# First weight unit and tokens loaded in three alternating pieces, in a one-core decoder step

## What was changed

The tokens and weight unit 0 are loaded in three pieces each (k-tiles 0-1, 2-3 and 4-7), in turn. TensorE takes chunks 0 and 1 piece by piece, with both banks open, and makes the sums of squares after chunk 0's last piece and before chunk 1's. It makes 8 products of ones instead of 13. Some semaphores are merged elsewhere, with the same order of waits (not shown).

```diff
+X_PIECES = [0, 2, 4, 8]
...
-        x_in = [sem("x_in0"), sem("x_in1")]
+        x_in = [sem("x_in0"), sem("x_in1"), sem("x_in2")]
+        first_in = [sem("first_in0"), sem("first_in1")]
...
             def load_x(a):
-                sp.dma_start(xT[:, 4 * a:4 * a + 4, :],
-                             x_t[512 * a:512 * a + 512, :].rearrange("(k p) t -> p k t", p=P)).then_inc(x_in[a], 16)
+                k, end = X_PIECES[a], X_PIECES[a + 1]
+                sp.dma_start(xT[:, k:end, :],
+                             x_t[P * k:P * end, :].rearrange("(k p) t -> p k t", p=P)).then_inc(x_in[a], 16)
+
+            def load_first_unit(a, signal):
+                k, end = X_PIECES[a], X_PIECES[a + 1]
+                sp.dma_start(slot[0].rearrange("p (k c) -> p k c", k=KT)[:, k:end, :], unit_src(0)[:, k:end, :]
+                             ).then_inc(signal, 16)
...
-            for u in range(U_KC):
+            load_x(0)
+            load_first_unit(0, first_in[0])
+            load_x(1)
+            load_first_unit(1, first_in[1])
+            load_x(2)
+            load_first_unit(2, ring_in[0])
+            for u in range(1, U_KC):
...
-                if u < 2:
-                    load_x(u)
                 load_unit(u)
...
+            act_e.wait_ge(x_in[0], 16)
             for half in range(2):
-                act_e.wait_ge(x_in[half], 16)
+                act_e.wait_ge(x_in[half + 1], 16)
                 a.activation(sq[0][:, 4 * half:4 * half + 4, :], xT[:, 4 * half:4 * half + 4, :],
                              ACT.Square).then_inc(sq_done, 1)
...
             for half in range(2):
-                dve.wait_ge(x_in[half], 16)
-                for k in range(4 * half, 4 * half + 4):
-                    gain(C_MIX, xT, hT, k)
+                for piece in range(2 * half, half + 2):
+                    dve.wait_ge(x_in[piece], 16)
+                    for k in range(X_PIECES[piece], X_PIECES[piece + 1]):
+                        gain(C_MIX, xT, hT, k)
                 dve.wait_ge(sq_done, half + 1)
...
             pe.wait_ge(pool_step, 2)
-            for n in range(13):
+            for n in range(8):
                 t.matmul(ps[7][:, 0:P], ones, ones, start=True, stop=True)
-            w_in_chunks(0)
+
+            def first_unit(c, piece):
+                w = slot[0].rearrange("p (k c) -> p k c", k=KT)
+                for k in range(X_PIECES[piece], X_PIECES[piece + 1]):
+                    if c == 0:
+                        pe.wait_ge(h_done, k + 1)
+                    last = t.matmul(ps[c][:, 0:T], w[:, k, c * P:(c + 1) * P], hT[:, k, :], start=(k == 0), stop=(k == KT - 1))
+                return last
+
+            for piece in range(2):
+                pe.wait_ge(first_in[piece], 16)
+                first_unit(0, piece)
+                first_unit(1, piece)
+            pe.wait_ge(ring_in[0], 16)
+            first_unit(0, 2).then_inc(proj, 1)
             pe.wait_ge(consts, 1)
             for half in range(2):
                 pe.wait_ge(sq_sum, half + 1)
                 last = t.matmul(ps[7][:, 0:T], ones, sq[0][:, 4 * half, :], start=(half == 0), stop=(half == 1))
             last.then_inc(ss_done, 1)
-            w_in_chunks(1, 2, 3, 4, 5, 6, 7, 8)
+            first_unit(1, 2).then_inc(proj, 1)
+            w_in_chunks(2, 3, 4, 5, 6, 7, 8)
```

More of the change, by code:

```diff
@@ L287, in hybrid_decoder_step @@
         w_upper_done, w_split, o_split, mem_split, x_split = map(sem, "w_upper_done w_split o_split mem_split x_split".split())
-        tok_ps, tok_done, fg_done, ln_done, scan_done, ex_in, ex_done, q2_done, k2_done, qk1_done = map(
-            sem, "tok_ps tok_done fg_done ln_done scan_done ex_in ex_done q2_done k2_done qk1_done".split())
+        tok_ps, tok_done, fg_done, ln_done, scan_done, ex_in, ex_done, q2_done, qk_done = map(
+            sem, "tok_ps tok_done fg_done ln_done scan_done ex_in ex_done q2_done qk_done".split())
         sp_zero, sc_ps, sc_done, upd_ps, chain_done, o_ps, o_done, os_ps, os_done = map(
@@ L299, in hybrid_decoder_step @@
             sem, "km_ps km_done q_ev qm_zero qm_done".split())
-        p_score, p_max, p_exp, p_done, s_max, s_exp, sp_done = map(
-            sem, "p_score p_max p_exp p_done s_max s_exp sp_done".split())
+        p_score, p_max, p_exp, p_done, s_soft, s_exp = map(
+            sem, "p_score p_max p_exp p_done s_soft s_exp".split())
         pt_ps, pt_done_a, pt_done_v, pv_ps, o_upper_done, o_lower_done = map(
@@ L308, in hybrid_decoder_step @@
             sem, "y_ps y_ev xc_done rsq_done rsq_sum rss_ps yrs_done r_rows_done rs_ps rs_done chosen_done gates_done".split())
-        pos_ps, gt_ps, most_done, b1_sub, b1_split, h_hi, h_rest, h_mid, h_split = map(
-            sem, "pos_ps gt_ps most_done b1_sub b1_split h_hi h_rest h_mid h_split".split())
+        choice_ps, most_done, b1_sub, b1_split, h_hi, h_rest, h_mid, h_split = map(
+            sem, "choice_ps most_done b1_sub b1_split h_hi h_rest h_mid h_split".split())
         oh_done, sel_done, selg_done, selgt_ps, selgt_done, xg_ps, xg_done_lo, xg_done_hi = map(
@@ L552, in _ @@
             pool.dma_start(st_f.rearrange("p (b v) -> p b v", v=P), s0.rearrange("n k v -> k n v")).then_inc(st_in, 16)
-            pool.wait_ge(qk1_done, 2)
+            pool.wait_ge(qk_done, 3)
             pool.memset(sc_p, 0.0).then_inc(sp_zero, 1)
@@ L773, in _ @@
             prompt_exp(0)
-            act_e.wait_ge(s_max, 1)
+            act_e.wait_ge(s_soft, 1)
             a.activation(pr_s, ps[7][:, 0:MEM], ACT.Exp, bias=snm, scale=X_SCALE, accum_out=ssm).then_inc(s_exp, 1)
@@ L872, in _ @@
                 middle_rows(n)
-            act_e.wait_ge(gt_ps, 1)
+            act_e.wait_ge(choice_ps, 3)
             act_e.wait_ge(selgt_zero, 1)
@@ L1034, in _ @@
             dve.wait_ge(ex_done, 3)
-            v.tensor_tensor(k2, pf, ex[0], ALU.mult).then_inc(k2_done, 1)
+            v.tensor_tensor(k2, pf, ex[0], ALU.mult).then_inc(qk_done, 1)
             evac(12)
@@ L1065, in _ @@
             dve.wait_ge(ex_done, 5)
-            v.tensor_tensor(q1, pq, ex[1], ALU.mult).then_inc(qk1_done, 1)
+            v.tensor_tensor(q1, pq, ex[1], ALU.mult).then_inc(qk_done, 1)
             dve.wait_ge(ex_done, 6)
-            v.tensor_tensor(k1, pf, ex[0], ALU.mult).then_inc(qk1_done, 1)
+            v.tensor_tensor(k1, pf, ex[0], ALU.mult).then_inc(qk_done, 1)
             evac(17)
@@ L1214, in _ @@
             link(v.tensor_reduce(smx, ps[7][:, 0:MEM], AX, ALU.max))
-            v.tensor_scalar(snm, smx, -X_SCALE, None, ALU.mult).then_inc(s_max, 1)
+            v.tensor_scalar(snm, smx, -X_SCALE, None, ALU.mult).then_inc(s_soft, 1)
             dve.wait_ge(s_exp, 1)
             link(v.reciprocal(srn, ssm))
-            v.tensor_scalar(pr_s, pr_s, srn, None, ALU.mult).then_inc(sp_done, 1)
+            v.tensor_scalar(pr_s, pr_s, srn, None, ALU.mult).then_inc(s_soft, 1)
             prompt_max(1)
@@ L1328, in _ @@
             dve.wait_ge(chosen_done, 1)
-            dve.wait_ge(pos_ps, 1)
+            dve.wait_ge(choice_ps, 1)
             pos = ps[6][:, 0:TT * NE].rearrange("p (t e) -> p t e", t=TT)
@@ L1356, in _ @@
             pick_bias(0, 0)
-            dve.wait_ge(pos_ps, 2)
+            dve.wait_ge(choice_ps, 2)
             link(v.tensor_reduce(most, ps[7][:, P - NE:P], AX, ALU.max))
@@ L1555, in _ @@
             w_in_chunks(14, 15, 16)
-            pe.wait_ge(k2_done, 1)
+            pe.wait_ge(qk_done, 1)
             token_major(k2, 2 * TT, True)
@@ L1560, in _ @@
             pe.wait_ge(std_done, 2)
-            pe.wait_ge(qk1_done, 2)
+            pe.wait_ge(qk_done, 3)
             for tt in range(2):
@@ L1710, in _ @@
             prompt_scores(2)
-            pe.wait_ge(sp_done, 1)
+            pe.wait_ge(s_soft, 2)
             for mt in range(2):
@@ L1820, in _ @@
                     last = t.matmul(ps[6][:, tt * NE:(tt + 1) * NE], w, c, start=(s == 0), stop=(s == tt))
-            last.then_inc(pos_ps, 1)
+            last.then_inc(choice_ps, 1)
             for s in range(TT):
@@ L1855, in _ @@
                 last = t.transpose(ps[7][0:NE, tt * P:(tt + 1) * P], gates[:, tt, :], ident)
-            last.then_inc(gt_ps, 1)
+            last.then_inc(choice_ps, 1)
             pe.wait_ge(y_ev, TT + 1)
```

## The program it belongs to

```python
def rms_norm(x, g):
    xf = x.astype(jnp.float32)
    y = xf * lax.rsqrt(jnp.mean(xf * xf, axis=-1, keepdims=True) + EPS)
    return (y * g.astype(jnp.float32)).astype(x.dtype)

def token_mixer(h, S0, lb, w_in, w_out, ...):        # h = rms_norm(x, norm_mix_g), 288 tokens x 1024
    p = h @ w_in                                     # 1024 x 3072
    q, f, i, g, u, v = jnp.split(p, [...], axis=-1)
    ...                                              # recurrence and spatial gating
    y = jnp.concatenate([o_a, o_b], axis=-1) @ w_out

def decoder_layer(x, ...):
    y, S_fin, vn = token_mixer(rms_norm(x, norm_mix_g), ...)
    x = x + y
    x = x + cross_attention(rms_norm(x, norm_x_g), mem_k, mem_v, w_xq, w_xo)
    x = x + moe_ffn(rms_norm(x, norm_ffn_g), w_router, b_router, w1, b1, w2, b2)   # top 4 of 32 experts
```

## Where the time went without the edit

| | before |
|---|---|
| median of 3 runs (range) | 1226.23 us (1225.77 to 1228.7) |
| profiled execution, span | 1222.9 us |
| TensorE (PE) busy | 1153.7 us (94%) |
| VectorE (DVE), ScalarE (ACT) busy | 428.5 us (35%), 240.6 us (20%) |
| DMA, over the span | 466.62 MB, mean 382 GB/s |
| chain that ended last, by engine | PE 59%, DMA 33%, DVE 4%, ACT 3% |

### One profiled run, no edit

One profiled execution on the slowest core, in us unless ns is written; L12 is line 12 of the kernel. 1 busy time (PEld: TensorE's weight loads), 2 busy tenths in 40 slices (PEclk: granted clock), 3 DMA queues, 4 the chain that ended last, 5 costly groups with the idle time before them and its releaser, 6 DMA issues.

```text
span 1222.9 us, 16919 instructions
## 1 busy us (share of the span) xinstructions
PE 1153.7 (94%) x6826; PEld 593.7 (49%) x6826; DVE 428.5 (35%) x857; ACT 240.6 (20%) x364; POOL 70.6 (6%) x107
## 2 busy tenths in 40 slices
PE   9999999999999999999999999999999999999996
PEld 7998899796343434333333333333333333333332
DVE  6798766466232212212222222121212122121214
ACT  4753343353011110100110011000110100010002
POOL 5302001142000000000000000000000000000000
PEclk9999999999999999999999999999999999999999
DMA  9465599998899999999999999999999999999994
GB/s 316 153 207 183 169 361 343 372 330 316 351 427 428 427 427 428 428 429 428 429 428 429 429 428 429 429 428 429 429 428 429 428 429 428 429 428 428 429 428 170
DMA packets 80186, 466.62 MB, mean 382 GB/s; under 512 B 4432, under 2 KB 51056, under 8 KB 55472
## 3 DMA queue, kind: packets, MB, share of 16 engines
q1 hardware_dynamic: 73248, 455.36, 91.0%
q0 software_dynamic: 1504, 6.13, 1.6%
q10 hardware_dynamic: 5392, 4.54, 1.2%
HBM read 460.32 MB, written 5.70 MB: 381 GB/s over the span
## 4 chain that ended last, share of the span: by engine, by line
PE 59%; DMA 33%; DVE 4%; ACT 3%; issue 1%; SPq 0%; ACTq 0%; DVEq 0%
DMA ring<-w 31%; PE bank L1897 21%; PE bank L1936 12%; PE bank L1523 7%; PE bank L1864 5%; PE bank L1835 3%; PE bank L1483 2%; PE bank L1661 2%; DMA ring<-w_in 2%; PE bank L1921 1%; DVE split L966 1%; ACT rest L886 1%; ACT split L633 1%; DMA ring<-w_xo 1%; PE bank L1891 1%
## 5 line engine op out<-in xcount | busy, mean ns | idle before, releaser
L1897 PE MATMUL bank<-ring,rest 128*64 128x512 f32 x2032 | 454.2, 595 | 35.0 <-DMA ring<-w 25.1
L1897 PEld LDWEIGHTS bank<-ring,rest 128*64 128x64 f32 x2032 | 145.2, 136 | 313.5 <-issue 260.0
L1936 PE MATMUL bank<-ring,rest 128*64 128x512 f32 x1024 | 226.8, 595 | 16.4 <-ACT rest L886 16.4
L1407 DVE TENSOR_SCALAR rest<-bank 128x512 f32<-128x512 f32 x32 | 22.1, 692 | 526.0 <-PE bank L1897 526.0
L1523 PE MATMUL bank<-split 128*128 128x288 f32 x896 | 144.8, 297 | 0.2 <-DVE split L1184 0.2
L1936 PEld LDWEIGHTS bank<-ring,rest 128*64 128x64 f32 x1024 | 70.8, 137 | 151.0 <-issue 127.8
L1523 PEld LDWEIGHTS bank<-split 128*128 128x128 f32 x896 | 128.5, 188 | 1.5 <-issue 0.6
L882 ACT ACTIVATE rest<-rest 128x512 f32<-128x512 f32 x32 | 20.2, 630 | 499.5 <-DVE rest L1407 499.5
L1864 PE MATMUL bank<-rest 128*128 128x512 f32 (+1 forms) x204 | 97.6, 607 | 1.3 <-ACT rest L894 1.3
L1351 DVE SCALAR_TENSOR_TENSOR rest<-bank,rest 128x128 f32<-128x128 f32 x132 | 37.0, 343 | 163.9 <-PE bank L1836 163.9
L894 ACT COPY rest<-bank 64x512 f32<-64x512 f32 x64 | 37.1, 580 | 224.7 <-PE bank L1936 223.9
(11 more groups left out here) (310 smaller groups left out, 795.6 us busy)
## 6 DMA issues: line engine op xcount, KB each, us to landing
ring<-w SPq DMA_DIRECT2D x191, 2048.0 KB, 32.2
ring<-w_in SPq DMA_DIRECT2D x12, 1024.0 KB, 7.7
ring<-k_t SPq DMA_DIRECT2D x8, 1024.0 KB, 12.7
ring<-v_c SPq DMA_DIRECT2D x8, 1024.0 KB, 7.6
ring<-w_xk SPq DMA_DIRECT2D x4, 1024.0 KB, 5.2
ring<-w_xv SPq DMA_DIRECT2D x4, 1024.0 KB, 7.0
ring<-w_out SPq DMA_DIRECT2D x4, 1024.0 KB, 7.9
ring<-w_xq SPq DMA_DIRECT2D x4, 1024.0 KB, 13.0
```

What stands on the lines that cost most here:

```text
L1897: last = t.matmul(out, slots[:, k, :], w[q], start=False, stop=(k == KT - 1))
L1936: last = t.matmul(ps[2][CAP * ds:CAP * ds + CAP, :], actT[:, at:at + CAP], w[:, b, 512 * ds:512 * ds + 512], start=(a == 0 and b == 0), st ...
```

## Timing with the edit

Run time stayed within half a per cent, up by 0.3%.

| | before | after |
|---|---|---|
| median (range), 20 runs each | 1225.75 us (1223.07 to 1228.7) | 1228.78 us (1225.97 to 1236.24) |
| ratio to before, 95% interval | | 1.003 (1.0021 to 1.004) |
| profiled execution, span | 1222.9 us | 1229.6 us |
| mean granted clock of TensorE in that execution | 0.997 | 0.993 |

The change made the kernel 0.3% slower, some 3 us. The profiled executions stand 6.7 us apart. The one of after, 1231.34 us among the timed runs, lies in their upper part: nine of the 20 runs had a mean granted clock of 0.993 or 0.994 and took 1229.3 us or more, the eleven others had 0.995 to 0.997 and took 1225.97 to 1228.9 us.

The account below looks back on a forecast made before the run. The first 18 us were taken as bound by landing, then TensorE; expert weights' transfers end the chain. Of 2.4 us gained at chunk 1, 1.5 reach the end: 1226.2 - 1.5 = 1224.7 us, range 1222.6 to 1227.2.

Parts of the forecast that it names:

- the sum: Start of the kernel to its end: chunk 1 ends 2.4 us earlier, of which an estimated 1.5 us reach the end.
- an earlier start carries through whole: Expert weights' transfers at the span's other end: each starts when TensorE frees a slot, so an earlier start carries through whole.
- off the path: Warm-up before chunk 0: eight products in place of 13 end near 4.9 us, when the first piece lands, costing nothing.
- The earlier landing: Weight unit 4's load, issued at 17.59 us before: issued 2.4 us earlier on a busy queue, lands perhaps 1 to 2 us earlier.
- 15.1 was forecast: End of chunk 1: 10.2 + 1.95, about 1.0 for the sums, and 1.95 give 15.1 us, 2.4 us earlier.
- 1.5 was forecast: Chunk 4 needs its weights' lower part; only the sums, some 0.4 us earlier, move it, so TensorE gains about 1.5 us.
- the forecast gain: Whole kernel: 1.5 us, an estimate, reach the end, 0.12%; chance of faster 0.13, the same 0.82.
- The forecast way to slower: Pieces at the start: passes stay at 0.228 us per 128 columns, chunk 1 ends near 20 us, kernel 1228.6 us; slower 0.05.

## Looking back

### Why the prediction was wrong

The forecast was 1224.7 us, 1.5 us faster; measured were 1228.78 us, slower by 0.3% (ratio 1.0021 to 1.004).

1. **The main cause lies where the sum did not look.** The sum covered the first 42 us and took it that an earlier start carries through whole, and no more than that. It held the smaller number of warm-up products (the products of ones ahead of the first chunk, eight in place of 13) to be off the path. In their own time they were; but five products fewer (and two waits more) move all of TensorE's code behind them. The last combine, in which TensorE multiplies the last expert's output into the sums behind the expert loop, at the other end of the span, then began 2.36 us after ScalarE had released it, against 0.04 us before. With five products of one column added to the changed kernel, TensorE began 0.04 us after ScalarE again and the kernel took 1225.4 us beside 1225.5 us of before (ratio 0.9984 to 1.0005). With the warm-up of the old kernel packed into eight products, and nothing of the pieces, TensorE began 2.79 us late and the kernel took 1229.73 us (ratio 1.002 to 1.0044). So moving the code back takes the measured loss away, and moving it alone brings a loss of that size. All seven profiled kernels agree: 2.36 and 2.79 us in the two that have 2288 and 2287 instructions of TensorE ahead of the loop, 0.04 us in the five that have 2291 or 2293, whatever their start.

2. **What the late begin is.** Behind the loop stands a branch, and the trace shows blocks of program being loaded on a queue that it names q8 instruction; that these are TensorE's is read from their times. The view of the DMA queues from 1212 to 1216 us, in 40 slices of 0.1 us, of the changed kernel and then of the changed kernel with the five small products (the slice with 164 GB/s is the block of 0.02 MB on this queue, the one with 82 a smaller block on another):

```profile
GB/s 0 0 0 0 0 0 164 0 0 0 0 0 0 0 0 0 0 0 82 0 0 0 0 0 0 0 0 0 0 0 0 0 0 0 0 0 0 0 0 0
...
q8 instruction: 1, 0.02, 1.5%
```

```profile
GB/s 0 0 0 0 0 0 0 0 0 0 0 0 164 0 0 0 0 0 0 0 0 0 82 0 0 0 0 0 0 0 0 0 0 0 0 0 0 0 0 0
...
q8 instruction: 1, 0.02, 2.1%
```

   In the changed kernel a block of 0.02 MB goes out at 1212.6 us, and the products begin 2.4 us later, at 1215.04. Its packet took 0.96 us (1.5% of the time of 16 engines in 4 us), so it had landed some 1.4 us before the products. With the five small products added the block goes out at 1213.2 us, and the products begin 0.2 us later, at 1213.44, before it has landed: they don't wait for it. In the old kernel with its warm-up in eight products too they begin 2.4 us after the block (1211.4 and 1213.82 us). This fits a combine whose code lies in the block that is still to come; it is read from these times and was not tested apart. The Trainium skill, "Runtime: NRT & Kernel Launch", section "Instruction fetch mechanics", says that engines are fed in blocks of 16 KiB and that a taken branch out of the resident blocks stalls until the target's block has been fetched. The trace agrees, with one block of 0.02 MB and 2.4 us from the start of its load to the first product.

3. **The clock at the end.** TensorE stood idle for 3.6 us ahead of the last combine and not for 1.3, and from about 1215 us the granted clock was 0.50, so the twelve passes took 7.25 us and not 5.55: 1.70 us in the profiled execution. The Trainium skill, "TensorE: Matmul & The Clock Gate", section "What's actually happening", says that the engine falls to 1.2 GHz when it has been idle and returns to 2.4 GHz after sustained work; the trace agrees, here and near 41 us.

4. **The earlier landing was mis-sized.** The step from "the load of weight unit 4 is issued 2.4 us earlier" to "it lands 1 to 2 us earlier" failed: issued 2.64 us earlier it landed 0.33 us earlier (30.72 against 31.05 us). The DMA engines were full (a busy share of 0.99 or more in every 2 us from 16 to 32 us) and the same bytes stood before and beside it. In the three other kernels with pieces in which those bytes were the same (with the five small products, or with five longer ones in TensorE's wait, of 512 or of 256 columns), it was issued 1.8 to 2.7 us earlier than before and ScalarE's split, which waits for it, began between 0.7 us earlier and 0.4 us later. With one load of 1088 KB moved out of its way it was there at 27.9 us, although it had been issued no earlier than before; that kernel took 1224.11 us (ratio 0.9967 to 0.9991).

5. **An engine that gains on its supplier idles.** Chunk 1 ended at 14.93 us (15.1 was forecast), and chunk 4 began 2.4 us earlier than before (22.52 against 24.94 us; 1.5 was forecast). But TensorE then waited 2.9 us before the token products, the next work that needs an eviction hanging on weight unit 4, where 0.7 us had been, and in the profiled execution ran at half clock from about 41 to 48 us: 2.85 us more for the same instructions. Of the forecast gain nothing measurable stayed: with the five small products added, and so without the late begin at the end, the ratio to before was 0.9995 (0.9984 to 1.0005). What the half clock costs in the median was not settled: with TensorE kept busy in that wait the clock stayed full, but the ratio of 0.9997 (0.9984 to 1.001) shows no gain. Of the twelve runs with the five small products one, the profiled one, had a mean granted clock of 0.994, and the eleven others 0.996 to 0.999; so that much half clock was rare there. Whether it is what sets the nine runs of the changed kernel with 0.993 or 0.994 apart isn't shown, as a mean doesn't tell where the clock was lost.

6. **The forecast way to slower did not happen in the profiled execution.** It was a half clock that lasts through the pieces to the end of chunk 1, near 20 us. There chunk 1 ended at 14.93 us; the clock fell later, when TensorE waited. With the five small products and the load of 1088 KB moved, chunk 1 did end late, at 17.62 us, of which the small products are 1.92 us; that kernel was not slower than before.

### What to carry to other kernels

When a change alters the number of instructions ahead of a loop, look at the first work behind the loop's closing branch: here five products fewer at the start made TensorE 2.4 us late some 1200 us on, and five products of one column cured it. The load into full DMA engines landed earlier here when bytes were taken from beside it, and hardly when it was issued earlier. And before speeding up an engine, look for the next wait on something that does not move: the gain becomes idle time there, and on TensorE idle time can cost clock as well.

### What the runs showed of the hardware that was not expected

- The first product behind a loop and a branch began 2.36 or 2.79 us after its release with 2288 or 2287 instructions of TensorE ahead of the loop, and 0.04 us after it with 2291 or 2293.
- A load issued 2.64 us earlier landed 0.33 us earlier; with 1088 KB less beside it and no earlier issue, it landed some 3.1 us earlier.
- In an idle stretch of 2.9 us on TensorE the granted clock fell to 0.50, and it stayed there for some 6 us of work; the same instructions, up to the end of chunk 11, took 2.85 us longer.
